# The indexed-attention loop of a decoder step: convolution taps summed in a PSUM bank in halves, transposes through one bank, additions that give the negated scaled minimum

## The edit

Three things change in the loop. First, DVE's taps work on 512 columns at a time, with the running sum in PSUM bank 5 instead of SBUF: 124 half taps in place of 62 full ones, one half of a channel tile after the other, each waiting for the one ahead of it. The last tap of a half writes SBUF. 20 of them stand ahead of the copy of the sample heads; each item then gets 1, in block 5 2, in blocks 6 and 7 3 (`TAPS_IN`). Second, since bank 5 is taken, both halves of an item's transposes go through bank 4: PE's step is now low transposes, values of the item before, high transposes (which wait for ACT's copy of the low ones), products; DVE copies the high half at the start of its step, and the next low transposes wait for that; ACT copies the low half of item i-1 ahead of the exponential of item i. Third, the additions are scaled by -1/8 and yield a minimum; the far one starts from the near one's minimum (so it waits for it, `self_.link`), and line 1413 goes; the exponential waits for `added`, with scale -1.

```diff
@@ -181,6 +181,9 @@
+TAPS_FIRST, TAPS_IN = 20, (1, 1, 1, 1, 1, 2, 3, 3)
+N_TAPS = 4 * CW
...
@@ -1000,21 +1010,17 @@
                 row = lg[i % 3][:, 0:P * (b + 1)]
-                act.wait_ge(mx_ok, i + 1)
+                if i >= 1:
+                    t0_copy(i - 1)
+                act.wait_ge(added, i + 1)
                 if h == 0 and b >= 2:
                     act.wait_ge(nrm, b - 1)
-                act.activation(row, row, ACT.Exp, bias=mx[:, i % 4, 2:3], scale=DH ** -0.5,
+                act.activation(row, row, ACT.Exp, bias=mx[:, i % 4, 2:3], scale=-1.0,
                                accum_out=rs[:, b % 2, h:h + 1]).then_inc(exp_ok, 1)
...
@@ -1334,24 +1340,30 @@
         dve.sem_inc(masked, 1)
-        sample_heads()
-        dve.wait_ge(ksm_out, 32)
...
+        def taps(count):
+
+
+            nonlocal n_tap
+            for n in range(n_tap, n_tap + count):
+                f, k = divmod(n, CW)
+                m, t0, j = f // 2, f % 2 * 512, HALO - k
+                acc = ps[:, 5, :]
+                if n:
+                    dve.wait_ge(tap, n)
+                if k == 0:
+                    dve.tensor_scalar(acc, u[:, m, j + t0:j + t0 + 512], cw[:, CT * j + m:CT * j + m + 1],
+                                      vec[:, 40 + m:41 + m], ALU.mult, ALU.add).then_inc(tap, 1)
+                else:
+                    dve.scalar_tensor_tensor(out=acc if j else y[:, m, t0:t0 + 512], in0=u[:, m, j + t0:j + t0 + 512],
+                                             scalar=cw[:, CT * j + m:CT * j + m + 1], in1=acc,
+                                             op0=ALU.mult, op1=ALU.add).then_inc(tap, 1)
+            n_tap += count
...
@@ -1385,7 +1397,16 @@
+        taps(TAPS_FIRST)
+        sample_heads()
+        dve.wait_ge(ksm_out, 32)
         for i in range(len(ITEMS) + 9):
+            if 2 <= i < len(ITEMS) + 2 and ITEMS[i - 2][0] >= 4:
+                n = i - 2
+                k = ITEMS[n][0] + 1 - 4
+                dve.wait_ge(t1_t, late(n + 1))
+                dve.wait_ge(pv, n - 1)
+                dve.tensor_copy(pt[n % 2][:, 4:4 + k, :], ps[:, 4, 0:k * P].rearrange("p (k n) -> p k n", k=k)).then_inc(t1_c, 1)
...
-                ins = dve.tensor_tensor_reduce(out=lg[i % 3][:, k0:ext], in0=pair(i)[:, k0:ext], in1=add, scale=1.0, scalar=CAUSAL,
-                                               op0=ALU.add, op1=ALU.max, accum_out=mx[:, i % 4, 0:1])
+                ins = dve.tensor_tensor_reduce(out=lg[i % 3][:, k0:ext], in0=pair(i)[:, k0:ext], in1=add, scale=-DH ** -0.5,
+                                               scalar=-CAUSAL, op0=ALU.add, op1=ALU.min, accum_out=mx[:, i % 4, 0 if b >= 2 else 2:1 if b >= 2 else 3])
                 if b >= 2:
+                    self_.link(ins)
...
-                dve.tensor_scalar(mx[:, i % 4, 2:3], mx[:, i % 4, 0:1], far, -DH ** -0.5, ALU.max, ALU.mult).then_inc(mx_ok, 1)
...
+            if i < len(ITEMS):
+                taps(TAPS_IN[ITEMS[i][0]])
...
@@ -1855,6 +1851,23 @@
+            if 2 <= i < len(ITEMS) + 2 and ITEMS[i - 2][0] >= 4:
+                n = i - 2
+                pe.wait_ge(t0_c, n + 1)
+                for k in range(4, ITEMS[n][0] + 1):
+                    mm = tr(ps[:, 4, (k - 4) * P:(k - 3) * P], lg[n % 3][:, k * P:(k + 1) * P])
+                mm.then_inc(t1_t, 1)
```

More of the change, by code:

```diff
@@ L994, in q_heads, with t0_copy @@
             ins.then_inc(qz_ok, 1)
+        def t0_copy(n):
+            k = min(ITEMS[n][0] + 1, 4)
+            act.wait_ge(t0_t, n + 1)
+            if n >= 2:
+                act.wait_ge(pv, n - 1)
+            act.activation(pt[n % 2][:, 0:k, :], ps[:, 4, 0:k * P].rearrange("p (k n) -> p k n", k=k),
+                           ACT.Copy).then_inc(t0_c, 1)
         act.wait_ge(qz_0, 1)
@@ L1009, in _ @@
                 q_heads(i // NH + 1)
[L1010 to L1017, removed]
+            if i == len(ITEMS):
+                t0_copy(i - 1)
             if i >= 14 and (i - 14) % 8 == 0:
@@ L1336, in _ @@
         dve.sem_inc(masked, 1)
-        sample_heads()
-        dve.wait_ge(ksm_out, 32)
[L1340 to L1350, removed]
+        n_tap = 0
+        def taps(count):
[14 more added lines that the diff above has]
+            n_tap += count
         def layer_norm():
-            dve.wait_ge(tap0, CW)
-            dve.wait_ge(tap1, CW)
+            dve.wait_ge(tap, N_TAPS)
             dve.wait_ge(p_conv, 1)
@@ L1833, in _ @@
                     pe.wait_ge(t0_c, n)
+                if late(n):
+                    pe.wait_ge(t1_c, late(n))
                 for k in range(min(b + 1, 4)):
@@ L1857, in _ @@
                 mm.then_inc(pv, 1)
+            if 2 <= i < len(ITEMS) + 2 and ITEMS[i - 2][0] >= 4:
[4 more added lines that the diff above has]
+                mm.then_inc(t1_t, 1)
+            if i < len(ITEMS):
+                b, h = ITEMS[i]
+                ext = P * (b + 1)
+                if h == 0:
+                    pe.wait_ge(qz_ok, b + 1)
+                if i >= 2:
+                    pe.wait_ge(added, i - 1)
+                for f in range(0, ext, 512):
+                    w = min(512, ext - f)
+                    mm = pe.matmul(pair(i)[:, f:f + w], qz[b % 2][:, h, :], kT_[:, h // 2, f:f + w], start=True, stop=True)
+                mm.then_inc(qk, 1)
             if i >= 13 and (i - 13) % 8 == 0:
@@ L1863, in _ @@
                 mm.then_inc(aT_n, 1)
-        pe.wait_ge(tap0, CW)
-        pe.wait_ge(tap1, CW)
+        pe.wait_ge(tap, N_TAPS)
         pe.wait_ge(added, N_ITEMS)
```

42 lines of the change are left out of this document (6 added, 36 removed).

## The computation

```python
sc = jnp.where(key_pos[None, None, :] <= q_pos[None, :, None], indexer_scores(qib, wb, k_idx), -jnp.inf)
_, idx = lax.top_k(sc, topk)                       # the picked keys of each query
logits = einsum(q, k[idx]) * HEAD_DIM ** -0.5 + bias
a = softmax(logits) @ v[idx]
u = glu[..., :D_CONV] * sigmoid(glu[..., D_CONV:])
c = silu(layernorm(causal_dwconv(concat([conv_prev, u]), conv_dw, conv_db)))   # 31 taps
x = x + concat([a, c]) @ w_o
```

## The kernel as it stood

| | us |
|---|---|
| median of 3 runs | 1982.12 |
| lowest, highest | 1979.86, 1987.33 |
| the profiled execution | 1980.32 |
| its span, first to last instruction | 1978.3 |
| PE busy | 1705.3 (86%) |
| DVE busy | 1223.9 (62%) |
| POOL busy | 754.5 (38%) |
| ACT busy | 548.9 (28%) |

### One profiled run, no edit

The page is one execution under the profiler, slowest core; times in us unless marked ns, Lnnn a source line. Parts: engine busy times, 40 slices in busy tenths (PEclk is TensorE's granted clock), DMA queues, the critical chain, the costliest instruction groups (busy, mean ns, idle before and its releaser), DMA issues.

```text
span 1978.3 us, 27650 instructions
## 1 busy us (share of the span) xinstructions
PE 1705.3 (86%) x10197; PEld 1550.4 (78%) x10197; DVE 1223.9 (62%) x1961; ACT 548.9 (28%) x1112; POOL 754.5 (38%) x401
## 2 busy tenths in 40 slices
PE   4389999996886778959968869999999999999983
PEld 3388899992653456739967759999999999999973
DVE  1454699999986998843363274545445454545456
ACT  4234621211221443431134133231122113212312
POOL 0412133328993397602300114354344434443420
PEclk9789999995877998979978679999999999999987
DMA  6301112211624000031101201111111111111102
GB/s 247 88 17 48 44 53 74 66 43 45 186 68 130 1 1 1 1 118 32 32 11 38 80 22 54 43 44 50 48 43 53 42 42 53 42 49 46 42 15 90
DMA packets 128845, 109.09 MB, mean 55 GB/s; under 512 B 10772, under 2 KB 110348, under 8 KB 128354
## 3 DMA queue, kind: packets, MB, share of 16 engines
q1 hardware_dynamic: 118597, 101.19, 16.7%
q10 hardware_dynamic: 10157, 6.67, 1.1%
HBM read 92.49 MB, written 16.00 MB: 55 GB/s over the span
## 4 chain that ended last, share of the span: by engine, by line
PE 74%; DVE 14%; ACT 4%; issue 4%; DMA 2%; SPq 1%; POOL 1%; ACTq 0%; DVEq 0%; POOLq 0%
PE ps L1571 54%; PE ps L1563 4%; DVE conv_sum L1348 4%; PE ps L1588 4%; PE ps L1804 2%; PE ps L1855 2%; PE ps L1826 1%; DVE n_rstd L1153 1%; DVE n_rstd L1158 1%; PE ps L1778 1%; DVE logits L1404 1%; PE ps L1759 1%; PE ps L1746 1%; PE ps L1671 1%; DVE logits L1407 1%
## 5 line engine op out<-in xcount | busy, mean ns | idle before, releaser
L1571 PE MATMUL ps<-h_hi,w_hi 128*128 128x344 f32 (+1 forms) x1752 | 563.9, 322 | 27.4 <-DVE h_lo L1377 21.8
L1571 PE MATMUL ps<-h_lo,w_hi 128*128 128x344 f32 (+1 forms) x1752 | 561.6, 321 | 0.0
L1571 PE MATMUL ps<-h_hi,w_lo 128*128 128x344 f32 (+1 forms) x1752 | 561.4, 320 | 0.0
L656 POOL TENSOR_SCALAR w_hi<-w_raw 128x1024 fp32r<-128x1024 f32 (+1 forms) x107 | 116.3, 1087 | 960.7 <-PE ps L1571 710.2
L1571 PEld LDWEIGHTS ps<-h_hi,w_hi 128*128 128x128 f32 (+1 forms) x1752 | 329.6, 188 | 31.2 <-issue 22.3
L1571 PEld LDWEIGHTS ps<-h_lo,w_hi 128*128 128x128 f32 (+1 forms) x1752 | 329.7, 188 | 2.4
L1571 PEld LDWEIGHTS ps<-h_hi,w_lo 128*128 128x128 f32 (+1 forms) x1752 | 329.9, 188 | 0.4
L658 POOL TENSOR_TENSOR w_lo<-w_raw,w_hi 128x1024 fp32r<-128x1024 f32 (+1 forms) x107 | 286.9, 2681 | 8.9
L1533 DVE TENSOR_TENSOR xT<-xT,ps 128x344 f32<-128x344 f32 x264 | 135.3, 513 | 173.1 <-PE ps L1571 172.3
L1514 DVE SCALAR_TENSOR_TENSOR up_conv<-up,fw,up_conv 128x1024 f32<-128x1024 f32 x44 | 61.9, 1406 | 197.4 <-ACT upl L1108 197.4
L1571 PE MATMUL ps<-g_hi,w_hi 128*128 128x344 f32 x528 | 169.3, 321 | 9.5 <-POOL g_lo L749 8.6
(11 more groups left out here) (326 smaller groups left out, 2740.0 us busy)
## 6 DMA issues: line engine op xcount, KB each, us to landing
w_raw<-in_w_up SPq DMA_DIRECT2D x44, 512.0 KB, 3.8
w_raw<-in_w_in SPq DMA_DIRECT2D x24, 512.0 KB, 3.8
w_raw<-in_w_down SPq DMA_DIRECT2D x22, 512.0 KB, 3.7
s_k_page<-in_cache_k SPq DMA_DIRECT2D x32, 256.0 KB, 2.9
s_v_pages<-in_cache_v SPq DMA_DIRECT2D x32, 256.0 KB, 3.0
x_spill<-xT SPq DMA_DIRECT2D x1, 4128.0 KB, 12.5
xT<-x_spill SPq DMA_DIRECT2D x1, 4128.0 KB, 13.7
x_tok<-in_x_prompt SPq DMA_DIRECT2D x2, 2048.0 KB
```

What stands on the lines that cost most here:

```text
L656: pool.tensor_scalar(view(wh), view(wr), 1.0, 0.0, ALU.mult, ALU.add).then_inc(w_hi, 1)
L1571: mm = pe.matmul(out, view(w)[:, k, m0:m0 + m], x(k), start=(k == 0 and q == 0), stop=(k == ktiles - 1 and q == 2))
```

## On the chip

New time over old: 0.9849, so faster.

The change makes the kernel faster: 1950.1 us in the median of 4 runs (1947.35 to 1959.38) against 1980.99 before (4 runs), a ratio of 0.9849 with a 95% interval of 0.9821 to 0.9877. The forecast was 1954 in a range of 1943 to 1972. The execution profiled after took 1947.35, its span is 1945.3: 33.0 less than the span of 1978.3 before, against 28.5 in the forecast's sum.

A forecast was written before the change was run, and what follows sets the result against it. DVE's taps, stretched by POOL, bound blocks 0 to 6 and PE block 7. Loop -35.5 us and start +6.95 give -28.5 from 1980.3, 1951.8; with 1.8 for the runs' median, 1954, range 1943 to 1972, chance 0.81.

The forecast's parts named there:

- What bounded the loop: Old item loop: DVE's taps, stretched by POOL, bound blocks 0 to 6, PE block 7; POOL working in six blocks.
- One half tap, t: Time of one 512-column DVE tap with its gap: 0.77 us, between 0.71 and 1.71, not stretched by POOL.
- Rival C: Half taps reading and writing one PSUM bank take 1.71 us: +54 us, 2036 us, slower than before; chance 0.05.
- The start: Ahead of the loop, 20 half taps delay the sample heads' copy, bias load and values load by 6.95 us.
- The loop: From the first item's addition to the last one's: 181.8 us instead of 217.3, a gain of 35.5 us.
- items' own sum: Loop: the largest of DVE's, PE's and ACT's item times, times eight per block, seven in block 7: 166.0 us.
- turnovers and hand-offs: Loop extras: seven block turnovers, 9.5 us, and hand-offs between close engines, 0.1 an item, 6.3 us.
- The tail: Behind the last addition: length stays; high copies move, PE's last values wait 0.7 us longer, reductions are released earlier.
- The later stages: Stages behind the loop: nothing else moves, they only start earlier by the net amount.
- Cost nothing: Loop: POOL's taps and bias tiles add no time, at most 33.03 us in block 6 against 31.0 + 2.2.
- Rival A: POOL still stretches half taps in the loop, t 1.02, slowing blocks 5 to 7: +10 us, 1964 us; chance 0.06.
- Rival B: Transposes and copies queue through bank 4, PE idling, 0.76 us in 32 late items: +24 us, 1978; chance 0.08.

The follow-up runs named there:

- parted half taps: The changed kernel with 11 of the 20 half taps ahead of the sample heads' copy and 9 behind it: 1941.92 us, ratio 0.9793.
- the last combination: The changed kernel with 9 half taps ahead of the sample heads' copy, 8 behind, 5 more in the third item, one in the last: 1934.66 us.
- fewer half taps: The changed kernel with half taps moved from block 7 (24 to 15) to blocks 3 (8 to 12) and 4 (8 to 13): 1941.76 us.

## Afterwards

### Why the prediction was right, point by point

**What bounded the loop.** That POOL held DVE's taps up, and that this set the loop, is shown by POOL's taps left out. Two readings were off: POOL works in seven of the eight blocks of the earlier trace rows, not six, and block 1, which has none of its work, was not stretched by it.

**One half tap, t.** Forecast 0.77, between 0.71 and 1.71; measured 0.753 and a distance of 0.785. That it is not stretched was the main reason for the gain, and the reason given (it has one SBUF tensor and one PSUM tensor, like the additions of the earlier trace rows) is borne out by the sum in SBUF: same length, same order, 46 us slower than the change in the medians. Undisturbed, two halves take 1.51 us against 1.27 for a full tap, so the halves add 14 us to DVE; the 42 us of waits that went outweigh them. Rival C is out by the even 748 to 757 ns.

**The start.** Forecast +6.95, measured +7.2, and it is a true cost: parted half taps give 6.5 back. That the number met is in part luck: the 20 half taps took 0.5 us longer than forecast and the bias load 0.5 longer than before, and masks that ended 0.8 earlier hid most of it. The prediction said that the 5.9 us of the bias load stay unused; that was the place for the better version.

**The loop.** Forecast 181.8, measured 174.8. The items' own sum of 166.0 came close, block by block: 10.4, 14.4, 14.2, 17.4, 21.8, 26.2, 31.0, 30.6 against 13.3, 12.4, 15.4, 18.6, 22.0, 27.3, 33.8, 32.1. Above it lie 8.8 us where turnovers and hand-offs were put at 15.8: this is the term that was mis-sized, by 7 us. Of the hand-offs' 6.3, put on all 63 items, about 4 had no ground: by the prediction's own times two engines are within 0.3 us of each other in blocks 2, 6 and 7 alone. In blocks 3 to 5 PE is busy nearly throughout (block 4: for all of 21.98), and they lie 1.2, 0.2 and 1.1 above the items' sums, where a turnover and hand-offs would be 2.2 each; that DVE's turnover instructions are hidden beside PE there was not tried. Block 1 was put too high by 2. In block 0 the prediction moved the values' load with the start but not what faster items make of it: PE reaches their first use before they land, 4.2 us of DVE's wait, shown by the load in two parts.

**The tail.** "The tail behind the last addition stays" failed: +4.6. Three half taps of the last item delay the copy ahead of the last transposes, PE idles, its clock falls to 0.50. Shown by the runs with one half tap there, where the tail takes 12.8 and 13.6 us, less than before the change. The prediction saw that the copies move, and not that three half taps stand ahead of one of them.

**The later stages.** They were to be as long as before, and took 2.3 us less, 2.2 of it in the layer norm (40.3 us to the output projection's first product, 42.5 before). Over all runs this stretch comes in two lengths, and they go with TensorE's clock, seen in how long the same products take: 40.1 to 40.9 us where PE's first 48 products there are busy for 15.8 to 16.7 us (16.0 in the change), 42.5 to 43.3 where they are busy for 18.2 to 19.1 (18.2 before). The clock in the tail alone doesn't decide which: after tails at 0.64 (the change) and 0.86 (the last combination) came the short one, after 0.93 (the kernel before) and 0.97 (fewer half taps) the long one, but so it did after 0.67 (the values in two) and 0.62 (full taps in SBUF). What sets it wasn't tried, so these 2.3 us are not shown to be the change's.

**POOL.** "Cost nothing": shown, 174.73 without its taps and 174.78 with them, and its products in the loop take 1.12 us, near their shortest as forecast (median 1.97 before).

**Rival A** was priced at 10 us by half of the mean stretched tap. What a half tap would do if POOL held it up is the run in SBUF, 46 us above the change: a wait doesn't shrink with the tap, so this price was far too low. **Rival B** did not come about in the loop: PE waits for DVE's copies 2.3 us in all. Its sign, PE idle ahead of the low transposes for DVE's copy, came in the tail, 2.13 us, and that is what cost 4.6 there. What was said for it doesn't follow: by the prediction's own times DVE and PE are within 0.3 us of each other in blocks 6 and 7, but not in block 4 (1.8 against 2.73) and block 5 (2.85 against 3.28). Its price, 24 us, was too low too: with the copy moved behind the additions it is 94, since the clock falls.

The mechanism was right, but that the sum came this near is luck: -7.0 in the loop and -2.3 behind it met +4.6 in the tail.

### What to carry to other kernels

When one instruction's time varies, look at what runs beside its long cases before putting a mean on it: here every long tap ended a fixed time after a POOL instruction, and moving one operand to PSUM, at no gain in its own length, took the wait away. Fill only time in which the engine waits for a transfer; idle time beside an engine that is nearly full costs a part of what is put there. A short wait of PE costs more than itself when TensorE's clock falls after it, so what stands ahead of the last copies of a stage is worth a look.

### What was not expected of the hardware

Taps with all tensors in SBUF and POOL's instructions excluded each other completely: 35 of 35 long taps of 1024 columns ended 1.07 to 1.09 us, and 45 of 45 of 512 columns 0.53 to 0.55 us, after a POOL instruction's end. An undisturbed half tap took the same with its sum in SBUF (752 ns) and in PSUM (753). And a stage in which PE waits about 2 us in each step ran at a granted clock of 0.71, with PE's busy time 1.6 times as long for the same work (49.4 against 31.3 us).
